# Mixture-of-experts routing: partial logits, a pairwise choice, and token lists formed by one-hot products

## The edit

Logits are computed transposed, from blocks of the router weights in four column groups that each hold partial sums; a product with a constant adds the four and turns them. Of the chosen group the two best experts are found by comparing each of its four with each. Gates follow after the lists, from one exponential. For the lists, each token tile makes a 128 x 128 one-hot of its ranks and multiplies it with token numbers spread over experts; ten such products are added in PSUM and copied to `tokrow`. The slots in DRAM are still computed and scattered, but between the experts. Filler products are 3 and 5 where there were 28, and in layer 1 slots are loaded in the order 2, 0, 1, 3.

```diff
+    t["stack"] = p[:, None] % 32 == np.arange(20)[None, :]
+    low = np.arange(4)[None, :] < np.arange(4)[:, None]
+    t["low4"] = np.tile(low.reshape(1, -1), (128, 1))
...
         def moe_pe(pe, l):
-            wr = P(f"wr{l}").rearrange("p (k n) -> p k n", k=KD)
+            w0 = PCOL[f"wr{l}"][0]
             def logits(k):
-                for i in (0, 4, 1, 2, 3):
-                    mm = pe.matmul(ps[3][0:ROWS[i], 20 * i:20 * i + 20], xT[:, k, 128 * i:128 * i + ROWS[i]], wr[:, k, :], start=(k == 0 and i == 0), stop=(k == KD - 1 and i == 3))
+                if k % 4 < 3:
+                    return
+                for tokens, bank in ((slice(0, 256), 3), (slice(256, SEQ), 7), (slice(SEQ, NTOK), 6)):
+                    for g in range(4):
+                        q = k - 3 + g
+                        mm = pe.matmul(ps[bank][32 * g:32 * g + 32, 0:tokens.stop - tokens.start], par[:, w0 + 20 * q:w0 + 20 * q + 32], xT[:, q, tokens],
+                                       start=(k == 3), stop=(k == KD - 1), tile_position=(0, 32 * g))
                 if k == KD - 1:
-                    mm.then_inc(sem(f"logits@{l}"), 1)
+                    mm.then_inc(sem(f"lpart@{l}"), 1)
             keep_clock(pe, 5)
             turn_pe(pe, f"ffn{l}", xhat, NT, turned=logits)
+            pe.wait_ge(sem(f"lrow0@{l}"), at(f"lrow0@{l}", 1))
+            pe.wait_ge(sem(f"lrow1@{l}"), at(f"lrow1@{l}", 1))
+            for i in range(NT):
+                mm = pe.matmul(ps[2][:, 20 * i:20 * i + 20], lpart[:, 128 * i:128 * i + 128], C("stack"), start=True, stop=True)
+            mm.then_inc(sem(f"logits@{l}"), 1)
+            keep_clock(pe, 3)
             pe.wait_ge(sem(f"chosen@{l}"), at(f"chosen@{l}", 1))
             for i in range(NT):
                 for q in range(i + 1):
                     n = ROWS[q]
-                    mm = pe.matmul(ps[4][0:ROWS[i], NE * i:NE * i + NE], count[0:n, int(q < i), 0:ROWS[i]], chosen[0:n, q, :], start=(q == 0), stop=(q == i))
+                    mm = pe.matmul(ps[4][:, NE * i:NE * i + NE], count[0:n, int(q < i), :], chosen[0:n, q, :], start=(q == 0), stop=(q == i))
             for q in range(NT):
                 mm = pe.matmul(ps[4][:, NE * NT:NE * NT + NE], count[0:ROWS[q], 1, :], chosen[0:ROWS[q], q, :], start=(q == 0), stop=(q == NT - 1))
             mm.then_inc(sem(f"ranks@{l}"), 1)
-            keep_clock(pe, 28)
+            for n in range(2 * NT):
+                c, i = divmod(n, NT)
+                pe.wait_ge(sem(f"onehot@{l}"), at(f"onehot@{l}", n + 1))
+                pe.matmul(ps[5][:, 0:NE], onehot[0:ROWS[i], n % 4, :], own_id[0:ROWS[i], c, i, :], start=(n == 0), stop=(n == 2 * NT - 1)).then_inc(sem(f"placed@{l}"), 1)
+            keep_clock(pe, 5)
...
+                if e == 0:
+                    pe.wait_ge(sem(f"ranks_read@{l}"), at(f"ranks_read@{l}", 1))
...
-            act.wait_ge(sem(f"gd@{l}"), at(f"gd@{l}", 1))
-            act.activation(r["gex"], r["gd"], ACT.Exp).then_inc(sem(f"gex@{l}"), 1)
-            act.wait_ge(sem(f"ed@{l}"), at(f"ed@{l}", 1))
-            act.activation(r["eex"], r["ed"], ACT.Exp).then_inc(sem(f"eex@{l}"), 1)
+            act.wait_ge(sem(f"lpart@{l}"), at(f"lpart@{l}", 1))
+            act.copy(lpart[:, 256:SEQ], ps[7][:, 0:256]).then_inc(sem(f"lrow1@{l}"), 1)
+            act.wait_ge(sem(f"gx@{l}"), at(f"gx@{l}", 1))
+            act.activation(r["gex"], r["gx"], ACT.Exp).then_inc(sem(f"gex@{l}"), 1)
...
-            link(v, v.memset(WK(6400, 100), 0.0))
-            link(v, v.memset(r["rank"], 0.0))
+            link(v, v.memset(lpart[:, NTOK:640], 0.0))
+            v.wait_ge(sem(f"lpart@{l}"), at(f"lpart@{l}", 1))
+            v.tensor_copy(lpart[:, 0:256], ps[3][:, 0:256])
+            v.tensor_copy(lpart[:, SEQ:NTOK], ps[6][:, 0:NDEC]).then_inc(sem(f"lrow0@{l}"), 1)
+            br = P(f"br{l}")
             v.wait_ge(sem(f"logits@{l}"), at(f"logits@{l}", 1))
-            br = P(f"br{l}")
-            link(v, v.tensor_tensor(logit[:, 0:4, :], ps[3][:, 0:80].rearrange("p (i n) -> p i n", i=4),
-                                    br.unsqueeze(1).broadcast_to([128, 4, 20]), ALU.add))
-            link(v, v.tensor_tensor(logit[0:NDEC, 4, :], ps[3][0:NDEC, 80:100], br[0:NDEC, :], ALU.add))
+            link(v, v.tensor_tensor(logit, ps[2][:, 0:20 * NT].rearrange("p (i n) -> p i n", i=NT), br.unsqueeze(1).broadcast_to([128, NT, 20]), ALU.add))
...
-            def first_max(vals, mx, eq, sel, smx, oh):
-                link(v, v.tensor_reduce(r[mx], vals, AX.X, ALU.max))
-                link(v, v.tensor_tensor(v4[eq], vals, b4(r[mx]), ALU.is_equal))
-                link(v, v.tensor_tensor(v4[sel], v4[eq], rev, ALU.mult))
-                link(v, v.tensor_reduce(r[smx], v4[sel], AX.X, ALU.max))
-                link(v, v.tensor_tensor(v4[oh], v4[sel], b4(r[smx]), ALU.is_equal))
-            first_max(G, "gmax", "geq", "gsel", "gmx", "goh")
-            v.tensor_tensor(v4["gd"], G, b4(r["gmax"]), ALU.subtract).then_inc(sem(f"gd@{l}"), 1)
+            link(v, v.tensor_reduce(r["gmax"], G, AX.X, ALU.max))
+            link(v, v.tensor_tensor(v4["geq"], G, b4(r["gmax"]), ALU.is_equal))
+            link(v, v.tensor_tensor(v4["gsel"], v4["geq"], rev, ALU.mult))
+            link(v, v.tensor_reduce(r["gmx"], v4["gsel"], AX.X, ALU.max))
+            link(v, v.tensor_tensor(v4["goh"], v4["gsel"], b4(r["gmx"]), ALU.is_equal))
             et = r["etmp"].rearrange("p (i e g) -> p i e g", i=NT, e=EPG)
             link(v, v.tensor_tensor(et, E_, v4["goh"].unsqueeze(2).broadcast_to([128, NT, EPG, NG]), ALU.mult))
             link(v, v.tensor_reduce(v4["es"], et, AX.X, ALU.add))
+            mine = v4["es"].unsqueeze(3).broadcast_to([128, NT, EPG, EPG])
+            other = v4["es"].unsqueeze(2).broadcast_to([128, NT, EPG, EPG])
+            low = C("low4").rearrange("p (e f) -> p e f", e=EPG).unsqueeze(1).broadcast_to([128, NT, EPG, EPG])
+            link(v, v.tensor_tensor(level, other, mine, ALU.is_ge))
+            v.tensor_tensor(above, other, mine, ALU.is_gt)
+            link(v, v.tensor_tensor(level, level, low, ALU.mult))
+            link(v, v.tensor_tensor(above, above, level, ALU.max))
+            link(v, v.tensor_reduce(v4["order"], above, AX.X, ALU.add))
+            link(v, v.tensor_scalar(r["oh"], r["order"], 1.5, None, ALU.is_lt))
+            def spread(dst, oh):
+                return v.tensor_tensor(dst, v4["goh"].unsqueeze(3).broadcast_to([128, NT, NG, EPG]), oh.unsqueeze(2).broadcast_to([128, NT, NG, EPG]), ALU.mult)
+            spread(chosen[:, :, :].rearrange("p i (g e) -> p i g e", g=NG), v4["oh"]).then_inc(sem(f"chosen@{l}"), 1)
+            own = r["OH"].rearrange("p (c i e) -> p c i e", c=2, i=NT)
+            v.wait_ge(sem(f"chosen@{l}"), at(f"chosen@{l}", 1))
+            for c in range(2):
+                link(v, v.tensor_scalar(r["oh"], r["order"], float(c), None, ALU.is_equal))
+                link(v, spread(own[:, c].rearrange("p i (g e) -> p i g e", g=NG), v4["oh"]))
+            if l == 0:
+                v.wait_ge(sem("ids_in"), at("ids_in", 16))
+                link(v, v.tensor_copy(r["idf"], ids[:, :]))
+            idf = r["idf"].unsqueeze(2).broadcast_to([128, NT, NE])
+            for c in range(2):
+                link(v, v.tensor_tensor(own_id[:, c], own[:, c], idf, ALU.mult))
+            v.wait_ge(sem(f"ranks@{l}"), at(f"ranks@{l}", 1))
+            ranks = ps[4][:, 0:NE * NT].rearrange("p (i e) -> p i e", i=NT)
+            for c in range(2):
+                i = v.tensor_tensor(own_rank[:, c], own[:, c], ranks, ALU.mult)
+            link(v, i)
+            link(v, v.tensor_reduce(r["rc"].rearrange("p (c i) -> p c i", c=2), own_rank, AX.X, ALU.add))
+            v.wait_ge(sem("iota_in"), at("iota_in", 16 * (l + 1)))
+            for n in range(2 * NT):
+                c, i = divmod(n, NT)
+                if n >= 4:
+                    v.wait_ge(sem(f"placed@{l}"), at(f"placed@{l}", n - 3))
+                v.tensor_scalar(onehot[0:ROWS[i], n % 4, :], iota[0:ROWS[i], :], r["rc"][0:ROWS[i], n:n + 1], None, ALU.is_equal).then_inc(sem(f"onehot@{l}"), 1)
+            v.wait_ge(sem(f"placed@{l}"), at(f"placed@{l}", 2 * NT))
+            v.tensor_copy(tokrow[:, :], ps[5][:, 0:NE]).then_inc(sem(f"tokens@{l}"), 1)
+            v.tensor_tensor(r["gx"][:, 0:20].rearrange("p (i n) -> p i n", i=NT), G, b4(r["gmax"]), ALU.subtract)
             link(v, v.tensor_reduce(r["em"], v4["es"], AX.X, ALU.max))
-            v.tensor_tensor(v4["ed"], v4["es"], b4(r["em"]), ALU.subtract).then_inc(sem(f"ed@{l}"), 1)
+            link(v, v.tensor_tensor(v4["gsel"], v4["oh"], v4["es"], ALU.mult))
+            link(v, v.tensor_reduce(r["v2"], v4["gsel"], AX.X, ALU.add))
+            v.tensor_tensor(r["gx"][:, 20:25], r["v2"], r["em"], ALU.subtract).then_inc(sem(f"gx@{l}"), 1)
             v.wait_ge(sem(f"gex@{l}"), at(f"gex@{l}", 1))
-            link(v, v.tensor_reduce(r["gsum"], v4["gex"], AX.X, ALU.add))
```

(128 more changed lines are left out.)

37 lines of the change are left out of this document (8 added, 29 removed).

## The program it belongs to

```python
def hier_moe(xn, w_grp, b_grp, w_er, b_er, w_gate, w_up, w_down):
    g_logits = (xn @ w_grp + b_grp).astype(jnp.float32)
    p_grp = jax.nn.softmax(g_logits, axis=-1)
    g_idx = jnp.argmax(g_logits, axis=-1)
    p_g = jnp.take_along_axis(p_grp, g_idx[..., None], axis=-1)
    e_logits = (jnp.einsum('btd,dge->btge', xn, w_er) + b_er).astype(jnp.float32)
    e_logits = jnp.take_along_axis(e_logits, g_idx[..., None, None], axis=-2)[..., 0, :]
    p_e = jax.nn.softmax(e_logits, axis=-1)
    top_p, top_i = lax.top_k(p_e, TOP_K)
    gates = p_g * top_p / jnp.sum(top_p, axis=-1, keepdims=True)
    ...
    h = jax.nn.silu(jnp.einsum('btd,edf->btef', xn, w_gate)) * jnp.einsum('btd,edf->btef', xn, w_up)
    h = h * dense_gate.astype(h.dtype)[..., None]
    return jnp.einsum('btef,efd->btd', h, w_down)
```

## Where the time went without the edit

| | before |
|---|---|
| median of 3 | 1352.14 us (1346.92 to 1354.94) |
| profiled execution, its own time | 1354.53 us |
| its span | 1352.8 us |
| TensorE busy | 1188.8 us (88%) |
| VectorE busy | 475.4 us (35%) |
| ScalarE busy | 280.4 us (21%) |
| DMA, mean over the span | 205 GB/s |
| chain that ended last | TensorE 75%, DMA 8%, VectorE 7%, issue 4% |
| routing of layer 0, in the chain | 258.09 to 312.62 us |
| routing of layer 1, in the chain | 1043.47 to 1098.12 us |

### Its profile

One profiled execution on the slowest core, in us unless ns is written; L12 is line 12 of the kernel. 1 busy time (PEld: TensorE's weight loads), 2 busy tenths in 40 slices (PEclk: granted clock), 3 DMA queues, 4 the chain that ended last, 5 costly groups with the idle time before them and its releaser, 6 DMA issues.

```text
span 1352.8 us, 15184 instructions
## 1 busy us (share of the span) xinstructions
PE 1188.8 (88%) x5554; PEld 695.6 (51%) x5554; DVE 475.4 (35%) x1105; ACT 280.4 (21%) x743; POOL 161.6 (12%) x171
## 2 busy tenths in 40 slices
PE   4999989978999971999998999969699789999970
PEld 4888444644444431874686666634234544444430
DVE  3799641341221116001113777632104402222115
ACT  4015351110111112100103656521101101111102
POOL 0101500021000003000010101022130130001003
PEclk9999999879999995999998999989799599999995
DMA  9604560512999976200303545597688418999915
GB/s 313 229 1 106 173 204 0 176 77 81 357 370 367 370 258 224 94 1 31 117 15 143 184 155 175 196 404 294 258 309 294 163 63 286 372 368 369 344 54 207
DMA packets 139653, 277.42 MB, mean 205 GB/s; under 512 B 7415, under 2 KB 85432, under 8 KB 139558
## 3 DMA queue, kind: packets, MB, share of 16 engines
q1 hardware_dynamic: 117302, 198.21, 42.6%
q0 software_dynamic: 17376, 60.34, 12.0%
q10 hardware_dynamic: 4896, 17.83, 3.2%
HBM read 241.81 MB, written 35.41 MB: 205 GB/s over the span
## 4 chain that ended last, share of the span: by engine, by line
PE 75%; DMA 8%; DVE 7%; issue 4%; ACT 3%; POOL 2%; POOLq 0%; SPq 0%; ACTq 0%; DVEq 0%
PE banks L1197 18%; PE banks L1239 16%; PE banks L1257 8%; PE banks L1153 4%; PE banks L419 4%; PE banks L612 4%; PE banks L502 3%; PE banks L1229 2%; PE banks L1735 2%; PE banks L1208 2%; DMA ring<-in_cache_v 2%; PE banks L582 2%; PE banks L1099 2%; POOL owner L1679 1%; PE banks L512 1%
## 5 line engine op out<-in xcount | busy, mean ns | idle before, releaser
L1239 PE MATMUL banks<-ring,work 128*128 128x512 f32 x512 | 225.2, 593 | 5.9 <-DVE work L1468 5.9
L1197 PE MATMUL banks<-xT,ring 128*128 128x272 f32 x768 | 179.6, 394 | 0.8 <-DVE xT L1122 0.8
L1239 PEld LDWEIGHTS banks<-ring,work 128*128 128x128 f32 x512 | 97.0, 190 | 127.3 <-issue 127.3
L1197 PEld LDWEIGHTS banks<-xT,ring 128*128 128x128 f32 x768 | 145.2, 191 | 30.5 <-DVE xT L1122 1.0
L1468 DVE TENSOR_TENSOR work<-banks,par 128x512 f32<-128x512 f32 x64 | 41.2, 686 | 253.5 <-PE banks L1229 253.5
L1257 PE MATMUL banks<-ring,work 128*128 128x512 f32 x256 | 115.6, 594 | 2.0 <-ACT work L1325 2.0
L1928 DVE SCALAR_TENSOR_TENSOR xhat<-work,par,xhat 128x512 f32<-128x512 f32 x120 | 91.1, 809 | 1.6
L1257 PEld LDWEIGHTS banks<-ring,work 128*128 128x128 f32 x256 | 46.1, 190 | 48.8 <-issue 45.9
L1319 ACT ACTIVATE work<-banks 128x256 f32<-128x256 f32 x32 | 12.3, 384 | 276.3 <-PE banks L1239 276.3
L612 PE MATMUL banks<-ring,xhat 128*128 128x512 f32 x128 | 58.9, 616 | 10.2 <-DMA ring<-in_attn_w_o 10.2
L1192 PE MATMUL banks<-con 128*128 128x512 f32 x132 | 63.3, 642 | 0.0
(11 more groups left out here) (264 smaller groups left out, 1375.7 us busy)
## 6 DMA issues: line engine op xcount, KB each, us to landing
ring<-in_moe_w_gate SPq DMA_DIRECT2D x34, 1024.0 KB, 8.4
ring<-in_moe_w_up SPq DMA_DIRECT2D x34, 1024.0 KB, 10.9
ring<-in_moe_w_down SPq DMA_DIRECT2D x34, 1024.0 KB, 13.7
ring<-in_cache_v POOLq DMA_DIRECT2D x52, 512.0 KB, 7.4
work<-in_cache_k SPq DMA_DIRECT2D x44, 512.0 KB, 4.6
y_rows<-work ACTq DMA_DIRECT2D x34, 512.0 KB, 7.0
ring<-in_cache_k SPq DMA_DIRECT2D x20, 512.0 KB, 4.2
ring<-in_conv_w_pw SPq DMA_DIRECT2D x8, 1024.0 KB, 13.4
```

The costliest lines, as they stand in the source:

```text
L1197: mm = pe.matmul(ps[b + c][:, 0:HTOK], w, x[:, k, HTOK * c:HTOK * c + HTOK], start=(k == 0), stop=(k == KD - 1))
L1239: mm = pe.matmul(ps[2 + par_][:, :], xgT[:, k, :], gu[:, k, :], start=(k == 0), stop=(k == KD - 1))
```

## Forecast, written ahead of the run

TensorE was taken to hold the chain of waits nearly everywhere but only wait in the two routing stretches, whose savings leave the span. 31 + 25 - 6 = 50 us less gave 1302 us, range 1289 to 1319.

## Timing with the edit

New time over old: 0.9741, so faster.

The changed kernel takes 1316.57 us (median of 4, 1315.46 to 1318.94) against 1352.93 us for the kernel before: a ratio of 0.9741, interval 0.9707 to 0.9775. The profiled execution took 1316.14 us, its span is 1314.4 us, 38.4 us less than before. TensorE is busy for 1147.0 us in place of 1188.8; filler makes up 34.7 us of that difference.

The account below looks back on a forecast made before the run.

Parts of the forecast that it names:

- Logits 11 us sooner: Routing: column groups leave the pace to 0.69 us evictions; logits near 266 us instead of 276.97, 11 us less.
- Choice 3 us shorter: Routing, choice of experts: some 13 dependent vector operations at 0.27 us each in place of 27, about 3 us less.
- Lists in 7 us in place of 24.4: Routing, token lists: scatters, reload and 27 slot operations leave, one-hot steps come; 17 us less.
- The rows land near 277 us in layer 0: Layer 0, first gather: rows in DRAM end last, near 277 us; gather starts near 277.5, 31 us earlier.
- The rows' store ends last in layer 1: Layer 1: store behind slot 3's load lands near 1069 instead of 1062.7 us; gather starts there, 25 us earlier.
- 3 us a layer given back by fewer fillers: Before the experts: with 3 and 5 fillers for 28, clock may stay 0.50 and experts start slow; 3 us per layer lost.
- The danger that the clock would stay at 0.50 through five experts: Expert loops, strongest way to slower: 0.50 for five 11.4 us periods, +57 us per layer, about 1,410 us; slower 0.02.
- The moved slot arithmetic and scatters fit under the experts' products: Expert loops: slot arithmetic and scatters moved there fit under the experts' products; no cost entered in the sum.

## Review

### Why the prediction was right, and where it was not

The forecast was 1302 us, between 1289 and 1319; measured were 1316.6 us against 1352.9, near the upper end of the range. The gain was put at 50 us and was 38.4 us in the profiled spans. What was to become shorter did so for the reasons given; the range was wide enough to hold a cost that had been put at nothing.

The main cause of the gain is a shorter routing: the time from the start of the product for the sampled rows, the last one ahead of it, to the first gather of rows, which nothing hides, fell from 59.6 to 30.1 us in layer 0 and to 38.3 us in layer 1. About half is the token lists: with the lists alone put back through DRAM the kernel took 1333.9 us, against 1316.6, and the gathers came 16.2 and 8.0 us later. The other half is logits and choice together: that same kernel still gathers 13.3 us earlier than the kernel before in both layers.

Point by point:

- Logits 11 us sooner, since the new form leaves the pace to the copies out of PSUM: measured 9.8 us in layer 0 and 10.0 in layer 1. How much of it is the shorter form depends on the clock. With the old logits alone put back, they were read 3.9 us later in layer 0, where the granted clock was 1.00 between 265 and 270 us, and 8.1 us later in layer 1, where it fell on the way. In the kernel before, the same products in layer 0 ran at 0.50. So the size was right, and up to 5.9 us of it are clock, which the forecast did not name.
- Choice 3 us shorter: 6.5 us from the read logits to the choice became 3.4. Right.
- Lists in 7 us in place of 24.4: the list was ready 6.9 us after the choice in layer 0 and 7.9 us in layer 1. Right.
- The rows land near 277 us in layer 0 and the gather starts there, 31 us earlier: it started 29.5 us earlier. The list was ready at 278.9 us and the rows landed at 280.0. The rows go to DRAM in two stores, and 277.0 was the landing of the first in the kernel before; the second, for the sampled rows, landed at 278.4, and the gather waits for both.
- The rows' store ends last in layer 1, so that the gather comes 25 us earlier and not 31: the mechanism is right. The list was ready at 1036.8 us and the rows landed at 1045.1. The size was off: 21.3 us. The store landed 38.0 us after the start of the sampled rows' product, where 35 had been put. The slot order did what was forecast, since with the slots in the old order alone the gather came 6.3 us sooner (the whole kernel took 1301.4 us). The rest is that 1062.7 us, from which the landing was worked out, was again the first store's, the second landing at 1064.6, and that in the old order too the second landed 1.3 us later than before, counted from the sampled rows' product.
- 3 us a layer given back by fewer fillers: 0.9 us in layer 0, where the last five fillers run in part at 0.50 and end 0.6 us after the rows have arrived; about 3.7 us in layer 1, where TensorE stood idle for 6.5 us and met expert 0 at a granted clock of 0.50. By the Trainium skill, page "TensorE: Matmul & The Clock Gate", Part 1, the low clock is the default state and activity releases it; this trace agrees in that idle time stood ahead of the 0.50 here, and with the old slot order, without it, the clock was 1.00. The danger that the clock would stay at 0.50 through five experts (about 1,410 us) did not come true: in layer 1 it stood at 0.50 from 1048.0 to 1058.3 us, within expert 0. (That case was set against 53 us of gain, where the sum has 50.)
- The moved slot arithmetic and scatters fit under the experts' products: this is the step that failed. The arithmetic did fit: TensorE's waits for VectorE ahead of the gate-up products were 6.1 us in all, and 5.9 before. The scatters did not: beside them the transfers moved 201 and 191 GB/s in two windows of layer 0 where 389 and 388 went through without them, and TensorE waited for the weights of experts 5 and 6, which the kernel before never did. The loops grew by 8.9 us for it over both layers, 7.8 in a repetition. With the scatters left out in layer 0 and issued four experts later in layer 1, every such wait was gone from the trace and the kernel took 1308.2 us (ratio to before 0.9677, interval 0.9638 to 0.9717, which overlaps that of the changed kernel, 0.9707 to 0.9775). The moved work was set against the experts' products alone, and not against the transfers, which are busy for 0.89 of these loops in the kernel before.

By the Trainium skill, page "DMA: Bandwidth & Descriptors", section "Specifications", a transfer under 512 B makes the DMA engines read, modify and write, and by its section "Issuing engines are not separate DMA queues" all issuers share the same 16 engines. A scatter here writes 4 B for each token, from GpSimd's queue, and slows weight loads that SyncE issued, so the sharing is as the page says. No run here tells whether the read and write of small packets is what slows them.

The size of the wait follows from the slack of the weight loads. In the kernel before, the last load of an expert landed 6.1 to 9.0 us before its first product; with one set of scatters near experts 5 to 9 it landed 0.0 to 1.6 us before it at experts 5 and 6, in each of the four profiles and both layers, also in the one with the slots in the old order, whose waits are 0.4 us in all. With the scatters late in layer 1 the slack fell to 0.4 us and no wait came. So one set of scatters costs the weight loads between about 6 and 13 us (an estimate: slack lost plus wait), and TensorE feels what goes beyond some 7 us. Why the same scatters cost now 6 and now 13 us stays open: the waits went from 0.4 us, with the old slot order, over 2.7 us, with the old logits, to 8.9 us as it is, and twice the scatters gave 11.4 us. And 2 to 3 us of any two profiles here differ in stretches whose code is nearly the same.

### What to carry to other kernels

Before work is moved off a serial stretch into a loop, ask of each piece which shared resource it takes there, and how long before its use each load lands. In this loop, whose transfers are busy for 89% of the time, loads landed some 7 us early, and ten scatters of a few bytes used that up, though the issuing engine was idle. When a serial chain is cut, look up what else must arrive at its end; here it was a store queued behind weights that were not needed for another three experts. And issue transfers in an order that leaves no idle time ahead of a fixed release, rather than in the order of use.

### What the hardware showed that was not expected

- Ten scatters of at most 128 entries of 4 B, spread over five experts, halved the rate of the 1 MB loads beside them for stretches of about 5 us (201 GB/s against 389). The kernel before landed each in 1.9 to 3.5 us ahead of its loops; beside the loads they took 7.4 us in the median.
- The same small products ran at a granted clock of 0.50 in the kernel before and 1.00 in the one with the old logits put back (265 to 270 us), though the routing ahead of them is the same. A part's worth, measured by difference, can then hold 6 us of clock.
- Putting the old logits back made the whole kernel no slower (ratio 0.9699 against 0.9741 and 0.9703). In layer 1 they only delayed a list that had to wait for the rows anyway, and TensorE, busy with filler until the rows had landed, met expert 0 at its full clock. In layer 0 they cost 4.8 us, which shorter waits for weights made up; that these belong to the old logits is not shown.
